# A transformer program on one NeuronCore: the first block's mixer split by token stream, one half placed among the expert gathers

### Which function is being tuned?

```python
# layer 0, the same for ctx with sh1c, s1c, g1c, sh2c, s2c, g2c
h_lat = x * (1.0 + s1) + sh1
mix_lat = chunk_mlp(h_lat, lat_chunks, *prm)
x = layer_norm(DN_ALPHA * x + g1 * mix_lat, ln_g[i, 0], ln_b[i, 0])
ffn_lat = peer_ffn(x * (1.0 + s2) + sh2, p_w_q[i], p_keys[i], p_u[i], p_v[i])
x = layer_norm(DN_ALPHA * x + g2 * ffn_lat, ln_g[i, 1], ln_b[i, 1])

def chunk_mlp(...):                      # w_in (1024, 2048), w_out (1024, 1024)
    u, v = jnp.split(jax.nn.gelu(h @ w_in), 2, axis=-1)
    v = layer_norm(v, norm_g, norm_b)    # then w_s (8, 128, 128) within chunks of 128 tokens
    return (u * s.reshape(bsz, t, A_WIDTH)) @ w_out

def peer_ffn(...):                       # per token: 8 heads x 16 picks of 16384 experts
    q = (xb @ w_q)                       # w_q (1024, 1024)
    ...                                  # top 16 of each half, top 16 of their sums: idx
    act = jax.nn.gelu(jnp.einsum('thkd,td->thk', u_tab[idx], xb)) * wts
    return jnp.einsum('thk,thkd->td', act, v_tab[idx])
```

### What does the change do?

`first_mix` becomes a set of small programs for one stream, called with `s` 0 (latent) and 1 (context). Stream 0 runs alone, ahead of the gathers. Stream 1 runs inside the steps of layer 0's `experts`: after step n each engine does the mixer's work up to slot n / 1.25, and the last slot is 166. Each stream reads all weights of the mixer and the queries for itself, in 64 blocks of 256 KB, through a landing ring of four, and its own rows of modulation and norm. `token` is read from `h` in SBUF and no longer copied into PSUM, whose first two banks the context passes now use. The norms that layer 1 does beside the gathers move to later groups, and buffers are laid out anew, so that the gathers wait for no buffer of the mixer.

```diff
 ROW_RING, DIAG_RING = 8, 8
+SPREAD = 1.25
...
-    LANDING, SPLITS = 3, 5
+    LANDING, SPLITS = 4, 5
-    COUNT = 4 * len(GROUPS)
+    BLOCKS = DB * len(GROUPS)
+    SLOTS = [8 + 2 * n for n in range(32)] + [77, 79, 81, 83, 86, 88, 90, 92] + [94 + 2 * n for n in range(8)] \
+        + [123 + 2 * n for n in range(16)]
...
+    landing, weights, hT, scores = buf.landing, buf.weights, buf.hT, buf.scores
+    n_rows, g_row, ws, keys = buf.n_rows, buf.g_row, buf.ws, buf.keys
+    u = h_rows = buf.u
+    qT = buf.u[:, :, :].rearrange("p t (a n) -> p (t a) n", n=SEQ)
+    v_rows = m_rows = buf.v_rows
...
+    def sync(sp):
+        for s in range(2):
...
+            for p in range(BLOCKS):
+                n = s * BLOCKS + p
+                matrix, first = GROUPS[p // DB]
+                if n >= LANDING:
+                    sp.wait_ge(chunk_low, n + 1 - LANDING)
+                sp.dma_start(landing[:, n % LANDING, :], matrix[p % DB * P:(p % DB + 1) * P, first:first + NC])\
+                  .then_inc(chunk_landed[n % LANDING], 16)
...
+    def pe_passes(pe, s):
+        for p in range(BLOCKS):
+            g, b, n = p // DB, p % DB, s * BLOCKS + p
+            yield SLOTS[p]
+            if b == 0:
+                before = g - 2 if s == 0 else g - 1
+                if before >= 0:
+                    wait_evicted(pe, s, before)
+            if p == 0:
+                pe.wait_ge(turn_low, 12 * s + 4)
+            if p in (32, 36):
+                pe.wait_ge(turn_low, 12 * s + 6 + (p - 32) // 2)
+            if p == 48:
+                pe.wait_ge(turn_low, 12 * s + 12)
+            pe.wait_ge(chunk_low, n + 1)
+            w = weights.part(slice(None), n % SPLITS)
+            if g < 6:
+                for t in range(2):
+                    mm = split_matmul(k, k.psum[:, bank_of(s, g, t), :], hT.part(slice(None), b, slice(t * P, (t + 1) * P)), w,
+                                      b == 0, b == DB - 1)
+            else:
+                tokens = hT.part(slice(None), b)
+                for m in range(4):
+                    to = k.psum[:, bank_of(s, g, m // 2), m % 2 * SEQ:(m % 2 + 1) * SEQ]
+                    mine = w.part(slice(None), slice(m * P, (m + 1) * P))
+                    first, last = b == 0 and m % 2 == 0, b == DB - 1
+                    nc.tensor.matmul(to, mine.high, tokens.high, start=first, stop=False, skip_group_check=True)
+                    nc.tensor.matmul(to, mine.high, tokens.low, start=False, stop=False, skip_group_check=True)
+                    mm = nc.tensor.matmul(to, mine.low, tokens.high, start=False, stop=last, skip_group_check=True)
+            mm.then_inc(chunk_used, 1)
+    def tensor(pe, s):
+        return [Aside(work(pe, s)) for work in (pe_passes, pe_spatial, pe_turns, pe_scores)]
...
+    def act_high(act, s):
+        for p in range(BLOCKS):
+            n = s * BLOCKS + p
+            yield max(0, SLOTS[p] - 9)
...
+    def dve_low(dve, s):
+        for p in range(BLOCKS):
+            n = s * BLOCKS + p
+            yield max(0, SLOTS[p] - 8)
+            dve.wait_ge(chunk_high, n + 1)
+            V.tensor_tensor(weights.low[:, n % SPLITS], landing[:, n % LANDING], weights.high[:, n % SPLITS].bitcast(F32),
+                            ALU.subtract).then_inc(chunk_low, 1)
...
+    def dve_first_picks(dve, first_pick):
+        yield 143.5
+        dve.wait_ge(copied[0], 1)
+        first_pick(0)
+        yield 164
+        dve.wait_ge(copied[1], 4)
+        first_pick(1)
+    def vector(dve, step, s, first_pick):
+        works = [dve_h1(dve, step, s), dve_v_norm(dve, step, s), dve_gates(dve, s), dve_rows(dve, step, s), dve_turns(dve, s),
+                 dve_out(dve, step, s), dve_x_norm(dve, step, s), score_copies(dve, V.tensor_copy, s, 0), dve_low(dve, s)]
+        if first_pick is not None:
+            works.append(dve_first_picks(dve, first_pick))
+        return [Aside(work) for work in works]
...
     def scalar_beside(act, group):
-        if group in (9, 17, 25):
-            first_root(act, group // 8 - 1)
+        if group in (17, 18, 25):
+            first_root(act, (17, 18, 25).index(group))
...
-        if group == 9:
+        if group == 17:
             first_gains(dve, step, 0)
             sums(dve, step, 0)
-        if group == 10:
+        if group == 18:
             first_norm(dve, step, 0)
-        if group == 17:
             sums(dve, step, 1)
-        if group == 18:
+        if group == 19:
             first_norm(dve, step, 1)
-        if group == 19:
+        if group == 20:
             step.settle()
             for t in range(2):
                 latent_norm(dve, step, t, moments[:, t, 0:1], inverse[:, t:t + 1], n_rows[:, 0, :], n_rows[:, 1, :], x_set)
...
-    token = k.psum[:, 0:2, :].rearrange("p b n -> p (b n)")
...
-            if g % H == 0:
-                dve.wait_ge(dots_done, g * TK)
-                step.mark(V.tensor_copy(token, h[:, g // H, :]))
-                step.settle()
+            token = h[:, g // H, :]
             for c in range(TK):
...
                 next(picking, None)
                 next(picking, None)
+                aside(n)
...
+        def run(asides):
+            for slot in range(2 * mixed1.last_slot + 1):
+                for aside in asides:
+                    aside.up_to(slot / 2)
+        def beside_picks(asides):
+            def up_to(n):
+                for aside in asides:
+                    aside.up_to(n / SPREAD)
+            return up_to
+        def nothing(n):
+            pass
         @block.gpsimd
         def _(pool):
             mixed1.pool(pool)
-            chosen1.pool(pool, mixed1.wait_picks_free, mixed1.wait_row_free)
+            chosen1.pool(pool, lambda engine: None, lambda engine, n: None)
             mixed2.pool(pool)
             chosen2.pool(pool, mixed2.wait_picks_free, mixed2.wait_row_free)
@@ -3149,10 +3108,10 @@
         @block.tensor
         def _(pe):
-            mixed1.tensor(pe)
-            chosen1.tensor(pe)
+            run(mixed1.tensor(pe, 0))
+            chosen1.tensor(pe, beside_picks(mixed1.tensor(pe, 1)))
             mixed2.tensor(pe)
-            chosen2.tensor(pe)
+            chosen2.tensor(pe, nothing)
         @block.scalar
         def _(act):
@@ -3160,10 +3119,10 @@
                 if g == 9:
                     take_root(act, 0)
-            mixed1.scalar(act)
-            chosen1.scalar(act, lambda g: mixed2.scalar_beside(act, g))
+            run(mixed1.scalar(act, 0))
+            chosen1.scalar(act, lambda g: mixed2.scalar_beside(act, g), beside_picks(mixed1.scalar(act, 1)))
             mixed2.scalar(act)
-            chosen2.scalar(act, beside)
+            chosen2.scalar(act, beside, nothing)
             take_root(act, 1)
         @block.vector
@@ -3176,10 +3135,11 @@
                 if g == 10:
                     tail_norm(dve, step, 0)
-            mixed1.vector(dve, step, lambda: chosen1.first_picks(dve, step))
-            chosen1.vector(dve, step, lambda g: mixed2.vector_beside(dve, step, g))
-            mixed2.vector(dve, step, lambda: chosen2.first_picks(dve, step))
-            chosen2.vector(dve, step, beside)
+            run(mixed1.vector(dve, step, 0, lambda g: chosen1.first_pick(dve, step, g)))
+            chosen1.vector(dve, step, lambda g: mixed2.vector_beside(dve, step, g),
+                           beside_picks(mixed1.vector(dve, step, 1, None)))
+            mixed2.vector(dve, step, lambda g: chosen2.first_pick(dve, step, g))
+            chosen2.vector(dve, step, beside, nothing)
             tail_sums(dve, step, 1)
             tail_norm(dve, step, 1)
```

More of the change, by code:

```diff
@@ L283, in first_mix @@
     chunk_landed = [sem(f"mix_landed{n}") for n in range(LANDING)]
[L284 to L287, removed]
+    h_rows_landed, v_rows_landed, ws_landed, n_rows_landed, g_row_landed, m_rows_landed, keys_landed, keys_clear = [
+        sem(n) for n in ("h_rows_landed", "v_rows_landed", "ws_landed", "n_rows_landed", "g_row_landed", "m_rows_landed",
+                         "keys_landed", "keys_clear")]
@@ L313, in sync @@
         for s in range(2):
+            if s == 1:
+                sp.wait_ge(scored, 8)
             for j, part in enumerate((1, 0)):
[L315 to L344, removed]
@@ L348, in turn_tile @@
[L348 to L367, removed]
@@ L369, in pe_spatial @@
[L369 to L384, removed]
@@ L386, in first_mix @@
-    TURNS_Y = [(t, 0, 12 + t // 2) for t in range(2)] + [(2, 0, 13), (3, 0, 13)] + [(t, 1, 14 + t) for t in range(4)]
-    def pe_turns(pe):
+                sp.dma_start(h_rows[:, j, :], row(s, part)).then_inc(h_rows_landed, 16)
+            for p in range(BLOCKS):
[5 more added lines that the diff above has]
+                  .then_inc(chunk_landed[n % LANDING], 16)
+                if p == 4:
+                    if s == 1:
+                        sp.wait_ge(h2_set, 2)
+                    for j, name in enumerate(("a_norm_g", "a_norm_b")):
```

(309 more changed lines are left out.)

261 lines of the change are left out of this document (38 added, 223 removed).

### What did one profiled run look like?

One profiled execution on the slowest core, in us unless ns is written; L12 is line 12 of the kernel. 1 busy time (PEld: TensorE's weight loads), 2 busy tenths in 40 slices (PEclk: granted clock), 3 DMA queues, 4 the chain that ended last, 5 costly groups with the idle time before them and its releaser, 6 DMA issues. The chain is left out here.

```text
span 3975.3 us, 38772 instructions
## 1 busy us (share of the span) xinstructions
PE 3402.0 (86%) x13268; PEld 2096.6 (53%) x13268; DVE 2606.1 (66%) x5089; ACT 1763.6 (44%) x3715; POOL 726.7 (18%) x780
## 2 busy tenths in 40 slices
PE   7698777778777778789877777769999998999998
PEld 2288422232222222257732222229988988988896
DVE  7747667676777677544676667657665656766565
ACT  6432344444444444444334444435554544545453
POOL 0000333333333333300033333320000000000000
PEclk9899999999999999999989999989999999999999
DMA  9731899999999999943289999976555554665553
GB/s 354 271 103 54 342 421 421 421 405 422 421 421 413 421 421 413 421 158 112 80 347 421 421 422 418 421 295 199 171 175 186 166 187 135 180 185 184 159 184 121
DMA packets 283962, 1140.25 MB, mean 287 GB/s; under 512 B 27594, under 2 KB 30154, under 8 KB 185456
## 3 DMA queue, kind: packets, MB, share of 16 engines
q0 software_dynamic: 110592, 805.36, 48.9%
q1 hardware_dynamic: 172752, 331.20, 25.9%
q10 hardware_dynamic: 420, 1.21, 0.1%
HBM read 1136.52 MB, written 1.15 MB: 286 GB/s over the span
## 5 line engine op out<-in xcount | busy, mean ns | idle before, releaser
L109 PE MATMUL psum<-rows,diag 128*128 128x512 f32 x3072 | 1526.0, 630 | 412.2 <-ACT diag L2030 412.2
L1987 DVE CUSTOM_DVE_ANT_0 rows<-rows,psum 128x1024 f32<-128x1024 f32 x768 | 937.1, 1220 | 576.1 <-DMA rows<-in_p_uv,place 571.4
L109 PEld LDWEIGHTS psum<-rows,diag 128*128 128x128 f32 x3072 | 551.5, 195 | 1386.1 <-ACT diag L2030 909.6
L1880 POOL DMA_INDIRECT rows<-in_p_uv,place x768 | 722.8, 941 | 1310.5 <-PE psum L109 1180.1
L3022 DVE TENSOR_TENSOR weights_low<-landing,weights_high 128x1024 fp32r<-128x1024 f32 x400 | 488.2, 1223 | 392.6 <-ACT weights_high L2643 391.9
L2643 ACT CAST weights_high<-landing 128x1024 fp32r<-128x1024 f32 x400 | 417.7, 1047 | 571.3 <-PE psum L109 389.0
L2017 ACT ACTIVATE acted<-dots 128x1 f32<-128x1 f32 x768 | 155.2, 202 | 993.6 <-DVE dots L1987 992.4
L2030 ACT ACTIVATE diag<-ident,weight 128x128 f32<-128x128 f32 x768 | 308.3, 401 | 71.8 <-PE psum L109 1.5
L109 PE MATMUL psum<-weights_high,hT_high 128*128 128x512 f32 x768 | 304.5, 396 | 1.3 <-DVE hT_low L2663 1.3
L109 PE MATMUL psum<-weights_high,hT_low 128*128 128x512 f32 x768 | 299.6, 390 | 0.0
L109 PE MATMUL psum<-weights_low,hT_high 128*128 128x512 f32 x768 | 299.3, 390 | 0.0
(11 more groups left out here) (415 smaller groups left out, 4284.1 us busy)
## 6 DMA issues: line engine op xcount, KB each, us to landing
landing<-in_w_in SPq DMA_DIRECT2D x192, 512.0 KB, 3.9
landing<-in_w_ff SPq DMA_DIRECT2D x128, 512.0 KB, 4.3
landing<-in_w_mod SPq DMA_DIRECT2D x96, 512.0 KB, 8.4
landing<-in_w_br SPq DMA_DIRECT2D x32, 512.0 KB, 4.3
rows<-in_p_uv,place POOLq DMA_INDIRECT x768, 15.3
landing<-in_b_w_in SPq DMA_DIRECT2D x24, 512.0 KB, 4.6
landing<-in_a_w_in SPq DMA_DIRECT2D x16, 512.0 KB, 4.8
landing<-in_p_w_q SPq DMA_DIRECT2D x16, 512.0 KB, 4.5
```

Source lines behind the costliest of these rows:

```text
L109: return k.nc.tensor.matmul(out, lhsT, rhs, start=first, stop=last)
L1880: k.nc.gpsimd.indirect_dma_start(rows[:, n % ROW_RING, :], None, k.given["p_uv"], bass.IndirectOffsetOnAxis(place[:, g % 4, c:c + 1], 0))\
L1987: V.tensor_tensor_reduce(u, u, token, 1.0, 0.0, ALU.mult, ALU.add, dots[:, g % 4, c:c + 1]).then_inc(dots_done, 1)
```

### How fast was the old version?

| | |
|---|---|
| time, median of 3 | 3974.48 us (3973.28 to 3976.56) |
| the profiled execution: its own time, and its span | 3977.09 us, 3975.3 us |
| PE busy | 3402.0 us (86%) |
| DVE busy | 2606.1 us (66%) |
| ACT busy | 1763.6 us (44%) |
| POOL busy | 726.7 us (18%) |
| gathers `rows<-in_p_uv,place` | 768, median 15.3 us from issue to landing |
| queue of the gathers | 805.36 MB |
| queue of the plain loads | 331.20 MB |

### What did the forecast say?

TensorE's matmuls were taken to bound the mixer, DMA the gathers after it. First gather 95 us sooner minus 54 for the context work's bytes gave 41 us faster: 3933 us, range 3902 to 3968.

### What happened to the run time?

The kernel now needs 1.5% less time.

The changed kernel takes 3916.71 us (median of 4 runs, 3916.09 to 3919.01), against 3975.38 us for the kernel before in the same session: a ratio of 0.9854, with a 95% interval of 0.9837 to 0.9871, or 58.7 us (1.5%) less. The profiled execution took 3916.81 us, its span 3915.0 us.

A forecast was written before the change was run, and what follows sets the result against it.

The forecast's parts named there:

- the terms for the first gather: Mixer's first stage: gains of 64, 27 and an estimated 20 us, with 15 taken off, put together as 95 us.
- seven loads of 512 KB: Context work under the gathers: its rows, counted as 3.5 MB of the 20.3 MB in all.
- the context work under the gathers pays only for its bytes: Layer 0's gathers: 20.3 MB at 387 to 418 GB/s cost 49 to 52 us, engines staying just below the queues.
- The strongest counter-case: Steps beside the mixer: gathers wait for busy engines, 105 us more, ending near 4035 us; slower overall was given 0.09.
- the first gather comes 95 us sooner: Mixer's first stage: with half of the mixer taken out, the first gather was to start 95 us earlier.
- 64 us for wide matmuls: Mixer's first stage: 576 matmuls of 512 columns, 0.222 us each, become 288, gaining 64 us.
- 27 for query matmuls: Mixer's first stage: 384 query matmuls, 0.14 us each, become 192, gaining 27 us.
- 20 for norms, transposes and scores: Mixer's first stage: doing these for two tiles fewer gains an estimated 20 us.
- 15 back for the poorer overlap of two tiles: Mixer's first stage: less hiding of norms, only six matmuls per weight block and VectorE's work cost 15 us.
- 54 us are given back: Layer 0's gathers: moving the context work's bytes costs 49 to 52 us, taken as 54 with some stalls.

### Why was the prediction right, and what it missed?

The kernel became 58.7 us faster, 3916.71 us; the forecast was 41 us, 3933 us, with 3902 to 3968 as its range. The direction, the mechanism and its two main prices were right; one gain was not counted. Three slips in its arithmetic change little: the terms for the first gather add up to 96 us, not 95; seven loads of 512 KB are 3.7 MB, not 3.5; and 105 us more than the forecast is 4038 us, not near 4035.

**The main cause: half of a stage that left the DMA queues nearly idle now runs under a stage that those queues bind.** The mixer's first stage now ends 101.4 us earlier (first gather at 299.0 us, before at 400.4). The gathers behind it take 40.7 us longer from first to last (1345.9 against 1305.2 us), and behind the last gather the two kernels take the same time to 0.4 us. When the context half was run ahead of the steps, with the same split, blocks and buffers, the kernel took 4024.0 us, 46 us more than the kernel before (3977.5 us in the same session): the split alone, as it is laid out here, loses, and placing it under the gathers is worth 107 us.

**That the context work under the gathers pays only for its bytes: right.** With only the 16.8 MB of context weights left out, and all matmuls, casts and norms kept, the kernel took 3873.5 us and the stretch of the gathers 42.6 us less. That is 16.8 MB at 394 GB/s, and the forecast had reckoned with 387 to 418 GB/s. The queues were full in both cases (share 1.01), so the added bytes push the gathers back by the time that they take.

**The strongest counter-case, that TensorE and VectorE, in order and some 90% busy, make the gathers wait, did not come about.** Beside the mixer TensorE was busy 259 of 300 us and VectorE 238 (86% and 79%). With the loads left out they were busier still, 276 and 251, and the gathers came as fast as before the change, 118 in 300 us against 120. The ring of eight rows and the slack on VectorE (it waited 101 us in 520 for landing rows) are the likely reason; no run made the ring shorter or took the slack away.

**That the first gather comes 95 us sooner: nearly right.** It was 101.4. The sum took off 64 us for wide matmuls, 27 for query matmuls and 20 for norms, transposes and scores, and put 15 back for the poorer overlap of two tiles. The two timelines divide the 101.4 us. The first wide matmul starts 18.9 us sooner (176.3 against 195.2 us). From there to the first query matmul it takes 63.1 us less (94.0 against 157.2), and TensorE's idle time in that stretch grows only from 12 to 16 us, so that of the 15 us for poorer overlap little is to be seen. From the first query matmul to the first gather it takes 19.4 us less (28.6 against 48.0) and not 27: in the kernel before, the first gather did not wait for all query matmuls, the last of which ended 22 us behind it.

**That 54 us are given back: this is the term that was mis-sized, by 13 us, since it left out a gain.** In the kernel before, four of the eight rows that hold gathered experts still lay on buffers of the mixer. The rows showed four gathers issued by 420 us, and the forecast read this as the start of the steps; but the fifth came only at 422.7 us, after a wait of 17.5 us for the last query matmuls, and the queues were 31% and 55% busy in the 20 us from 410. The changed kernel issues eight gathers in a row, and the queues stay full. 11.4 us of unused queue time have gone; add them to the 40.7 us and the moved bytes cost 52 us, where the forecast had 49 to 52 for them, and 54 with stalls. With the changed kernel's fifth gather held back about as long, its last gather came 6 us later against its first, and the total of 3920.8 us is too near to 3916.7 to decide, because there the context stream's loads run in the gap. So the end of the gap is seen in the traces, and its full worth in the kernel before is worked out, not tested.

The first gather accounts for 6.4 us and the stretch for 13.3 us, less 0.4 us behind the last gather: the 19.3 us between the forecast sum (41 us) and the difference of the two spans (60.3 us).

### What carries over to other kernels?

When one stage binds the DMA queues and another leaves them idle, independent work of the second can be worth moving under the first, even if its weights must then be read twice. In this case its price was its bytes at the full queues' rate, and not its busy time, with TensorE up to 92% and VectorE up to 84% busy and a ring of eight buffers between them and the queues; how short the ring or how busy the engines may be was not tried. Splitting without the overlap cost time here. Where a row says that a few transfers started early, look at when the next ones followed: a ring that starts half usable left the queues 31% and 55% busy just where they became the limit.

### What did the runs show of the hardware?

With the token in SBUF, issuing a gather mostly takes longer when it begins while a dot runs. In the kernel before (token in PSUM) 12 of 80 gathers from 500 to 700 us were issued while a dot ran, and none took over 0.94 us. With the context stream run ahead, so that nothing but the steps runs there, 10 of 81 were issued beside a dot, and 9 of them took 1.0 to 2.0 us; each of the nine ended 0.80 to 0.82 us behind the end of its dot. Two pairs from the timeline of that run: the first issue ends 0.81 us behind the dot's end, the second begins 0.14 us ahead of the next dot and is not held.

```profile
606.37 1.23 DVE L1934 CUSTOM_DVE_ANT_0 rows<-rows,h 128x1024 f32<-128x1024 f32 x1 [0.72 <-DMA rows<-in_p_uv,place]
606.42 1.99 POOL L1830 DMA_INDIRECT rows<-in_p_uv,place  x1 [4.46 <-PE psum L110]
...
608.71 0.94 POOL L1830 DMA_INDIRECT rows<-in_p_uv,place  x1 [0.30 <-issue]
608.85 1.23 DVE L1934 CUSTOM_DVE_ANT_0 rows<-rows,h 128x1024 f32<-128x1024 f32 x1 [0.71 <-DMA rows<-in_p_uv,place]
```

From 500 to 800 us the mean issue rose from 936 ns in the kernel before to 1035 ns in that run, and to 1146 ns in the changed kernel, where other VectorE instructions with both inputs in SBUF, such as the one that makes the low parts, run as well. No cost in time is to be seen: in those 300 us that run issued 122 gathers, the kernel before 120, both at 421 GB/s, and POOL waits for a free ring row anyway. No run put the token alone back into PSUM. The Trainium skill, "SBUF — State Buffer", section "Who interferes with whom", says that a VectorE instruction with two SBUF inputs contends with a GpSimd instruction that reads SBUF; these rows agree with that, the gather reading its row numbers (`place`) from SBUF, with 0.94 us alone and up to 1.99 us beside a dot.
